# All input blocks requested at the start, and the samples' output projection in four column groups

## The diff under test

Every input block gets a place of its own (five in the second activation buffer, six in the space of the resident output weights, two in the scratch) and all 13 transfers are asked for at the start; TensorE waits for the identity matrix alone before the first transpose. In the first layer, key pieces and the first half of the values are placed between the input blocks, and the value projection is split into two halves of 128 columns in all layers. In the output projection the sample block moves to a place ahead of the last three prompt blocks, and its four column quarters go to four groups of 32 PSUM partitions of one bank, one contraction step after the other, instead of to four banks. Resident output weights and convolution state are loaded only after the input has been transposed.

```diff
 def kv_pieces(l):
-    return [(128 * l, 128)] + full_pieces(l)
+    c0 = 128 * (l + 1)
+    cut = c0 + 512 * ((NP - 128 - c0) // 512)
+    cut = cut if NT - cut <= 512 else NP - 128
+    return [(128 * l, 128)] + pieces(c0, cut) + [(cut, NT - cut)]
...
 def z_blocks(l):
-    return list(range(l + 1, NPB + 1))
+    return list(range(l + 1, NPB - 3)) + [NPB] + list(range(NPB - 3, NPB))
...
 def z_segments(l, k):
+    if z_blocks(l)[k] == NPB:
+        return [(None, list(range(16)))]
...
 def layer_order(l):
     if l == 0:
+        ready = {1: [("K", 0, 0), ("K", 1, 0)], 5: [("K", 0, 1)], 6: [("K", 1, 1)], 9: [("K", 0, 2)], 10: [("K", 1, 2)]}
+        for blk in range(NPB + 1):
+            out += [("X", blk, g) for g in range(4)]
+            out += ready.get(blk, [])
+            out += [("V", blk - 1, 0)] if blk >= 1 else []
         for kc2 in range(2):
-            out += [("K", kc2, p) for p in range(np_k)] + [("KT", kc2, 0), ("KS", kc2, 0)]
+            out += [("K", kc2, 3), ("KT", kc2, 0), ("KS", kc2, 0)]
+        out += [("V", blk, 1) for blk in range(NPB)]
...
-    out += [("V", blk, 0) for blk in range(l, NPB)]
-    out += [("VS", 0, 0), ("SC", 0, 0)]
+        out += [("V", blk, half) for half in range(2) for blk in range(l, NPB)]
+    out += [("VS", 0, 0), ("VS", 0, 1), ("SC", 0, 0)]
...
-        xst = [bufB[:, :, :].rearrange("p c m -> p (c m)")[:, 4096 * i:4096 * (i + 1)].bitcast(F32) for i in range(5)]
+        xst = ([bufB[:, :, :].rearrange("p c m -> p (c m)")[:, 4096 * i:4096 * (i + 1)].bitcast(F32) for i in range(5)]
+               + [wres[:, 2 * i:2 * i + 2, :].rearrange("p c m -> p (c m)").bitcast(F32) for i in range(6)]
+               + [scr[:, D * i:D * (i + 1)] for i in range(2)])
...
         def _(h):                                            (TensorE)
-            e.wait_ge("const_dma", 16 * 5)
+            e.wait_ge("id_dma", 16)
...
                         if first:
-                            if k >= 1:
+                            if blk == NPB:
+                                e.wait_ge("s_gated", 16 * (l + 1))
+                            elif k >= 1 and blocks[k - 1] == NPB:
+                                e.wait_ge("z_sum", 4 * (K - 2) + q + 1)
+                            elif k >= 1:
                                 e.wait_ge("z_sum", 4 * (K - 1) + q + 1)
...
+                            if blk == NPB:
+                                for q4 in range(4):
+                                    ins = h.matmul(ps[SB][q4 * 32:q4 * 32 + nrow, :], lhsT=mcols(l, kc, c_lo, nrow),
+                                                   rhs=w[:, q4 * 512:(q4 + 1) * 512], start=(kc == 0), stop=(kc == 15))
+                                continue
                             ins = h.matmul(ps[ZB[q]][0:nrow, :], lhsT=mcols(l, kc, c_lo, nrow),
...
         def _(h):                                            (ScalarE)
-            for (t, d) in ((idf, identd), (sinkbc, sinkd), (sinkrow, sinkrd), (cw, cwd), (dms, dmsd)):
+            h.dma_start(out=idf[:], in_=identd[:, :]).then_inc(sems["id_dma"], 16)
+            for blk in range(1, NPB + 1, 2):
+                h.dma_start(out=xst[blk][:, :], in_=x_from(blk)).then_inc(sems["x_dma%d" % blk], 16)
+            for (t, d) in ((sinkbc, sinkd), (sinkrow, sinkrd), (cw, cwd), (dms, dmsd)):
                 h.dma_start(out=t[:], in_=d[:, :]).then_inc(sems["const_dma"], 16)
-            for blk in range(NPB + 1):
-                c_lo, nrow = xblock(blk)
-                if blk % 2 == 1:
-                    if blk >= 5:
-                        e.wait_ge("pe_group", GR.done("X", blk - 5, 3))
-                        e.wait_ge("x_dma%d" % (blk % 5), 16 * (blk // 5))
-                    h.dma_start(out=xst[blk % 5][0:nrow, :], in_=x_from(blk)).then_inc(sems["x_dma%d" % (blk % 5)], 16)
...
         def _(h):                                            (GpSimd; masks now after the third weight)
-            h.dma_start(out=dm[:], in_=dmd.rearrange("p (t s) -> p t s", t=5)).then_inc(sems["const_pool"], 16)
-            h.dma_start(out=cmask[:], in_=cmd[:, :]).then_inc(sems["const_pool"], 16)
...
                 if i % 4 == 3 and i // 4 < NRES:
                     kc = i // 4
                     e.wait_ge("pe_z", 4 * first_block(l))
+                    e.wait_ge("pe_group", GR.done(0, "X", NPB, 3))
                     h.dma_start(out=wres[:, kc, :], in_=woutd[l * 16 + kc]).then_inc(sems["wres_dma"], 16)
```

More of the change, by code:

```diff
@@ L27 @@
 HB = (5, 3)
+SB = 7
 NRES = 12
@@ L107, in output_order @@
             if l < DEPTH - 1:
[L108 to L112, removed]
+                if z_blocks(l)[k - 1] == NPB:
+                    out += {0: [("LC", k - 2, l)], 2: [("ZT", k - 2, l)], 3: [("LC", k - 1, l)]}.get(j, [])
+                elif z_blocks(l)[k - 2] == NPB and k >= 2:
+                    out += {0: [("ZT", k - 2, l)], 1: [("LC", k - 1, l)], 3: [("ZT", k - 1, l)]}.get(j, [])
+                elif len(segs) == 8:
+                    out += {4: [("LC", k - 1, l)], 6: [("ZT", k - 1, l)]}.get(j, [])
+                elif len(segs) == 4:
+                    out += {1: [("LC", k - 1, l)], 3: [("ZT", k - 1, l)]}.get(j, [])
         out.append(("LN", k, 0))
@@ L207, in __init__ @@
                 self.at[l, kind, c, p] = n
-                scalar = kind in SCALAR_FREES or (kind == "V" and c == NPB - 1)
+                scalar = kind in SCALAR_FREES or (kind == "V" and c == NPB - 1) or (kind == "X" and p % 2 == 0)
                 if scalar:
@@ L235, in weight_table @@
         for item in ORDER[l]:
-            if item[0] not in RING or item[0] in ("SC", "UC"):
+            if item[0] not in RING or item[0] in ("X", "SC", "UC"):
                 continue
@@ L239, in weight_table @@
             name = {"KT": "K", "KS": "K", "VS": "V"}.get(kind, kind)
-            keys = [("V", 0), ("V", 1)] if name == "V" else [(name, c)]
-            for key in keys:
-                seen.setdefault(key, []).append(GR.at[l, kind, c, p])
+            seen.setdefault((name, p if name == "V" else c), []).append(GR.at[l, kind, c, p])
         for key, groups in seen.items():
@@ L280 @@
      "xb_cast", "pe_ht", "ht_copy", "kv_out", "uc_out", "cache_out"]
-    + ["w_dma%d" % i for i in range(3)] + ["x_dma%d" % i for i in range(5)]
+    + ["w_dma%d" % i for i in range(3)] + ["x_dma%d" % i for i in range(NPB + 1)]
     + ["zr_out%d" % i for i in range(2)] + ["x_in%d" % i for i in range(3)] + ["x_out%d" % i for i in range(3)])
@@ L457, in input_here @@
                 if l == 0:
-                    e.wait_ge("ring_act", 2 * (blk + 1))
-                    e.wait_ge("ring_dve", 2 * (blk + 1))
-                else:
-                    e.wait_ge("ht_copy", 2 * (first_block(l - 1) + z_blocks(l - 1).index(blk) + 1))
-            e.wait_ge("const_dma", 16 * 5)
[L464 to L475, removed]
+                    for g in range(4):
+                        e.wait_ge(*GR.free[GR.at[0, "X", blk, g]])
+                else:
+                    order = z_blocks(l - 1)
+                    e.wait_ge("ht_copy", 2 * (first_block(l - 1) + max(order.index(b) for b in order if b <= blk) + 1))
+            e.wait_ge("id_dma", 16)
             for l in range(DEPTH):
@@ L515, in _ @@
                         e.wait_ge("pt_sbuf", gs + 1)
-                        e.wait_ge(*GR.free[GR.at[l, "V", NPB - 2, 0]])
-                        e.wait_ge("v_new", 2 * l + 1)
+                        e.wait_ge(*GR.free[GR.at[l, "V", NPB - 2, 1]])
+                        e.wait_ge("v_new", 4 * l + 2)
                         e.wait_ge("gated", gs - 1 if i >= 2 else steps0)
@@ L563, in _ @@
                                            start=(first and kc == kcs[0]), stop=(final and kc == kcs[-1]))
-                            if blk == NPB and q == 3 and kc in RING_KC:
+                            if blk == NPB - 1 and q == 3 and kc in RING_KC:
                                 ins.then_inc(sems["wz_done"], 1)
                         if final:
-                            ins.then_inc(sems["pe_z"], 1)
+                            ins.then_inc(sems["pe_z"], 4 if blk == NPB else 1)
                     elif kind == "ZT":
@@ L649, in _ @@
                         e.wait_ge("z_sum", 4 * (first_block(l) - 1) + bank + 1)
-                    if kind == "SC":
+                    if kind == "X":
+                        nrow = xblock(c)[1]
+                        e.wait_ge("x_dma%d" % c, 16)
+                        for j in range(4):
+                            kc = p * 4 + j
+                            ins = h.transpose(out=ps[bank][:, j * 128:j * 128 + nrow],
+                                              in_=xst[c][0:nrow, kc * 128:(kc + 1) * 128], identity=idf[0:nrow, 0:nrow])
+                        ins.then_inc(sems["pe_group"], 1)
+                    elif kind == "SC":
                         e.wait_ge("state_dma", 16 * (l + 1))
@@ L673, in _ @@
                         s, m = xblock(c if kind == "V" else NPB)
```

(49 more changed lines are left out.)

36 lines of the change are left out of this document (15 added, 21 removed).

## The program it belongs to

```python
def combine(x, o_att, o_conv, g_att, g_conv, w_out, ln_g, ln_b):
    mix = jnp.concatenate([o_att * jax.nn.silu(g_att), o_conv * jax.nn.silu(g_conv)], axis=-1)
    out = jnp.einsum('btm,md->btd', mix, w_out)
    return layer_norm(DEEPNORM_ALPHA * x + out, ln_g, ln_b)

def reference(...):
    ...
    for l in range(DEPTH):                                   # 4 layers, D_MODEL 2048
        q, k, v, g_a, b_g, u, g_c = split_projection(xp, w_in[l])
        o_att = prompt_window_attention(q, k, v, sinks[l])   # window 128, 16 heads, 4 KV heads
        cy, c_state = causal_conv(u, conv_w[l], jnp.zeros((b, CONV_WIDTH - 1, CONV_DIM), u.dtype))
        xp = combine(xp, o_att, b_g * cy, g_a, g_c, w_out[l], ln_g[l], ln_b[l])
        ...
        q, k, v, g_a, b_g, u, g_c = split_projection(xs, w_in[l])
        o_att, k_buf, v_buf = sample_window_attention(q, k, v, cache_k[l], cache_v[l], sinks[l])
        cy, c_state = causal_conv(u, conv_w[l], state_conv[l])
        xs = combine(xs, o_att, b_g * cy, g_a, g_c, w_out[l], ln_g[l], ln_b[l])
    ...
```

## The kernel as it stood

| | before |
|---|---|
| time, median of 3 | 2918.57 us (2916.69 to 2921.92) |
| profiled execution: time | 2920.75 us |
| profiled execution: span of the slowest core | 2919.2 us (cores 2898.7 to 2919.2) |
| TensorE (PE) matmul busy | 2747.8 us, 94% |
| VectorE (DVE) busy | 1622.0 us, 56% |
| ScalarE (ACT) busy | 989.1 us, 34% |
| chain that ended last | PE 80%, DVE 9%, DMA 4%, issue 3%, ACT 3% |

### One profiled run, no edit

One profiled execution on the slowest core, in us unless ns is written; L12 is line 12 of the kernel. 1 busy time (PEld: TensorE's weight loads), 2 busy tenths in 40 slices (PEclk: granted clock), 3 DMA queues, 4 the chain that ended last, 5 costly groups with the idle time before them and its releaser, 6 DMA issues.

```text
span 2919.2 us, 53811 instructions; the slowest of 8 cores (2898.7 to 2919.2 us)
## 1 busy us (share of the span) xinstructions
PE 2747.8 (94%) x18176; PEld 1447.5 (50%) x18176; DVE 1622.0 (56%) x3936; ACT 989.1 (34%) x2742; POOL 151.3 (5%) x286
## 2 busy tenths in 40 slices
PE   2899999998999999999899999999999999999998
PEld 2654444443446555555444655555444544444443
DVE  1135655555773365565667445655567435555567
ACT  1123334443432333334433233343333233333320
POOL 0000000000000000000000000000000000000000
PEclk7899999999999999999999999999999999999999
DMA  6243333325333433433353344444353444444442
GB/s 169 75 71 56 61 63 52 66 52 117 116 132 93 80 66 55 67 66 64 57 168 132 91 83 73 71 69 72 66 160 127 97 83 80 73 74 79 93 140 105
DMA packets 60379, 256.21 MB, mean 88 GB/s; under 512 B 6992, under 2 KB 12560, under 8 KB 47616
## 3 DMA queue, kind: packets, MB, share of 16 engines
q0 software_dynamic: 43680, 145.18, 29.3%
q1 hardware_dynamic: 14976, 101.10, 9.6%
q10 hardware_dynamic: 1456, 6.49, 0.8%
HBM read 356.19 MB, written 45.78 MB: 138 GB/s over the span
## 4 chain that ended last, share of the span: by engine, by line
PE 80%; DVE 9%; DMA 4%; issue 3%; ACT 3%; DVEq 0%; ACTq 0%; POOL 0%; POOLq 0%
PE ps L450 51%; PE ps L561 17%; PE ps L677 3%; PE ps L494 2%; PE ps L507 2%; PE ps L523 2%; DMA sb_bufB<-xin 1%; DVE sb_scr L1058 1%; DVE sb_scr L1062 1%; ACT sb_scr L802 1%; PE ps L473 1%; DMA sb_bufA<-ck 1%; DMA sb_bufB<-ck 1%; PE ps L584 1%; ACT sb_Sp L731 1%
## 5 line engine op out<-in xcount | busy, mean ns | idle before, releaser
L450 PE MATMUL ps<-sb_bufA,sb_wbuf 128*128 128x512 bf16 (+5 forms) x4864 | 915.5, 345 | 12.3 <-DVE sb_bufB L1040 12.1
L450 PE MATMUL ps<-sb_bufB,sb_wbuf 128*128 128x512 bf16 (+5 forms) x4864 | 843.8, 328 | 20.2 <-DVE sb_bufA L1040 20.2
L450 PEld LDWEIGHTS ps<-sb_bufA,sb_wbuf 128*128 128x128 bf16 x4864 | 432.8, 98 | 445.1 <-issue 22.6
L450 PEld LDWEIGHTS ps<-sb_bufB,sb_wbuf 128*128 128x128 bf16 x4864 | 408.7, 98 | 418.4 <-issue 34.5
L731 ACT ACTIVATE sb_Sp<-sb_Sp,sb_negm 128x257 f32<-128x257 f32 x608 | 305.3, 504 | 676.4 <-DVE sb_negm L917 676.4
L912 DVE SCALAR_TENSOR_TENSOR sb_Sp<-sb_dm,ps 128x256 f32<-128x256 bf16 x608 | 226.8, 414 | 56.6 <-PE ps L494 56.0
L561 PE MATMUL ps<-sb_wres,sb_bufB 128*128 128x512 bf16 (+1 forms) x1056 | 250.5, 388 | 6.7 <-DVE sb_bufB L1097 4.2
L739 ACT COPY sb_PTsb<-ps 128x512 bf16<-128x512 bf16 x304 | 176.5, 581 | 212.2 <-PE ps L507 207.8
L1114 POOL DMA_DIRECT2D sb_wbuf<-win x208 | 110.1, 530 | 2473.4 <-PE ps L450 1657.4
L561 PE MATMUL ps<-sb_wres,sb_bufA 128*128 128x512 bf16 (+1 forms) x960 | 228.6, 389 | 6.9 <-ACT sb_bufB L860 6.9
L917 DVE TENSOR_REDUCE sb_negm<-sb_Sp 128x2 f32<-128x514 f32 x304 | 209.2, 688 | 42.3 <-ACT sb_Sp L727 13.2
(11 more groups left out here) (157 smaller groups left out, 2272.8 us busy)
## 6 DMA issues: line engine op xcount, KB each, us to landing
sb_wbuf<-win POOLq DMA_DIRECT2D x208, 512.0 KB, 5.2
sb_wres<-wout POOLq DMA_DIRECT2D x48, 512.0 KB, 7.7
xres<-sb_bufA SPq DMA_DIRECT2D x20, 1024.0 KB, 3.9
sb_bufB<-xres SPq DMA_DIRECT2D x18, 1024.0 KB, 5.5
sb_bufA<-xin SPq DMA_DIRECT2D x11, 1024.0 KB, 4.9
xres<-sb_bufB SPq DMA_DIRECT2D x10, 1024.0 KB, 3.9
sb_bufA<-xres SPq DMA_DIRECT2D x9, 1024.0 KB, 5.6
y<-sb_bufB SPq DMA_DIRECT2D x8, 1024.0 KB, 3.9
```

The lines of the kernel that those rows point to most:

```text
L450: ins = h.matmul(ps[bank][:, 0:n], lhsT=w[:, kc, :], rhs=hcols(l, kc, s, n), start=(kc == 0), stop=(kc == 15))
```

## Expected

The prediction took TensorE to bound the kernel, 2747.8 of 2919.2 us busy. From the profiled span: 2919 - 35 (start) - 34 (sample block) + 1.5 (end) = 2851.5, so 2851 us, range 2825 to 2882.

## Timing with the edit

The kernel now needs 2.8% less time.

The changed kernel takes 2837.58 us, the median of three (2835.82 to 2837.86), against 2918.57 us: 81 us less. The ratio of the mean times is 0.9719, with a 95% interval of 0.9697 to 0.9741. TensorE is busy for 2696.9 us, 95% of the span (2747.8 us before).

A forecast was written before the change was run, and what follows sets the result against it.

The forecast's parts named there:

- The start: Input, keys and values of the first layer: 64.8 us of waits fall to 30 us, a gain of 35 us.
- one pool of 64.8 us: TensorE's waits before 151.9 us: 22.8 us for constants and 42.0 us for input; not all of it can go.
- 12 us for the first blocks: Wait that stays at the start while the first input blocks land, estimated at about half of the present start wait.
- 18 us for weights: Wait allowed at the start for the value weights, sharing transfers with the input, and the fourth weight, awaiting its buffer.
- 87.1 us of work, which the change keeps: First layer's keys and values end at 151.9 us; less 64.8 us of waits, this work stays, moved between input blocks.
- The sample block: In each output projection, 64 products fall from 15.0 to some 4 us; less 2.5 us, 8.5 us gained, four times: 34 us.
- four products into two column halves: Profile reading: these take 0.30 us where four full ones take 0.39, so four column groups should need about a quarter.
- VectorE's debt: Same per-block normalisation in the sample block's shorter slot: VectorE falls behind and 2.5 us a layer is taken back.
- The tail: At the kernel's end a 128-row block is normalised and stored last, not 16 rows: 1.5 us more.
- The prediction's way to a slower kernel: Groups run one after another, VectorE stalls following blocks, early keys and values wait for weights: 2928 us; chance of slower 0.02.

## Afterwards

### Why the prediction was right, and where its terms were off

**The main cause: the input asked for at once.** The start shrank from 150.6 to 111.6 us on the median core, 39.0 of the 80.4 us. ScalarE had issued the request for every odd block from the same stream of instructions in which it casts the transposed blocks, so each request stood behind casts of the block ahead of it. SyncE's requests for the even blocks waited too, for a free buffer, but all six waits of TensorE for input stood ahead of an odd block, and the even one behind it followed without a wait. With the requests of both put back (input transposed before the keys, TensorE waiting for the identity matrix alone), the first stage took 146.3 instead of 111.0 us and the kernel 2874.6 instead of 2837 us. The prediction read this from the waits for input, 42.0 us, and from ScalarE's first request for input at 25.75 us, and forecast 35 us. (The prediction says that block 0 was transposed by then; 12 of its 16 transposes were.)

**Of what the start gives, one share was placed wrongly.** The prediction counted the 22.8 us of waiting for constants beside the 42.0 us for input as one pool of 64.8 us, of which 30 us would stay: 12 us for the first blocks and 18 us for weights. 32.3 us did stay: 12.3 us for the identity matrix and a first block, 16.8 us for weights, and 3.2 us for ScalarE, which the sum did not have. But the two waits are not independent: with the wait for constants shortened and the requests as before, the start was only 4.3 us shorter, since the transposes then waited 16.9 us for the next block, where they had waited 6.3 us.

**The step that failed: "87.1 us of work, which the change keeps".** The prediction took the time at which the first layer's keys and values end, 151.9 us, less 64.8 us of waits, for work that stays as it is. On the slowest core of the changed kernel the same point comes at 112.0 us with 32.3 us of waits: 79.7 us of work, 7.4 us less. The waits fell by 32.5 us (34.8 us forecast), so it is the shorter work by which the start gained more than forecast. The 192 transposes of full input blocks account for it. They held TensorE for 36.4 us before and 14.2 + 12.3 + 2.1 = 28.6 us after (groups by line, busy us, mean ns; before, then after):

```profile
L473 PE MATMUL ps<-sb_idf,sb_bufB 128*128 128x128 f32 x192 | 36.4, 372 | 65.4 <-DMA sb_bufB<-xin 42.0 <-DMA sb_dms<-dms 22.8 <-ACT sb_bufA L708 0.4
```

```profile
L661 PE MATMUL ps<-sb_idf,sb_bufB 128*128 128x128 f32 x80 | 14.2, 345 | 15.5 <-DMA sb_idf<-ident 9.6 <-ACT sb_bufA L813 3.2 <-DMA sb_bufB<-xin 2.7
L661 PE MATMUL ps<-sb_idf,sb_wres 128*128 128x128 f32 x96 | 12.3, 275 | 0.0
L661 PE MATMUL ps<-sb_idf,sb_scr 128*128 128x128 f32 x16 | 2.1, 275 | 0.0
```

The granted clock is the reason. In the start before it was 0.55 to 0.85 in the stretches between 24 and 80 us, with a wait of 5 to 9 us ahead of each pair of blocks (a mix of its levels, 2.4 GHz, shown as 1.00, and 1.2 GHz). From 44 to 110 us of the changed kernel, with the long waits over, it was 1.00. A pair of blocks, 32 transposes, took 6.60 us before, in a stretch with a clock of 0.66, and 4.19 us at 1.00 in the kernel that transposes all input first:

```profile
47.47 6.60 PE L473 MATMUL ps<-sb_idf,sb_bufB 128*128 128x128 f32 x32 [8.87 <-DMA sb_bufB<-xin]
```

The same stretch in both kernels (from:to in us, length, busy time of PE, PEld, DVE, ACT and POOL, then the granted clock; before, then after):

```profile
48.00:56.00 8.00, 6.07 (x31) 5.83 (x29) 2.76 (x4) 2.35 (x4) 0.00 (x0) 0.66 0.51 137
```

```profile
48.00:56.00 8.00, 8.00 (x64) 5.63 (x63) 3.35 (x6) 2.35 (x4) 0.00 (x0) 1.00 1.00 294
```

**Keys and values between the input blocks gain nothing.** With all input transposed first and the keys and values behind it, the first stage took 111.0 us and the kernel 2836.4 to 2837.6 us, the same as the changed kernel. The transfers ended at about 56 us, the transposes at 62.3 us, and 49 us of products followed. In the changed order TensorE waits for weights among the blocks instead, and the products placed there only make up for it.

**The sample block: right, and for the stated reason.** The column groups overlap, as the prediction read from four products into two column halves: 64 products of 16 rows went from 13.9 us to 3.6 us in a layer (about 4 us forecast). The 15.0 us that the prediction set against it held 1.07 us of transposes of another block, which the change keeps. With the block put back to the end of the layer and its quarters into four banks, the output projections went back to 191.0, 174.0, 160.1 and 141.2 us, from 182.8, 165.4, 150.7 and 136.2 us, and the kernel to 2863.5 to 2868.6 us from 2837.6 us. Moving the block without the groups gave nothing (2865.0 and 2868.2 us). The groups without the move gave 2853.8 and 2855.7 us: VectorE then had two normalisations to do behind the last full block, the tail grew from 12.5 to 19.0 us and the next layers' keys started with waits.

**VectorE's debt: about right in sum, wrong by layer.** The prediction took back 2.5 us in each layer, because VectorE has the same normalisation to do in a shorter time. The products saved 10.3 us a layer and the output stages shrank by 10.2, 10.0, 7.7 and 5.0 us, so 0.1, 0.3, 2.6 and 5.3 us were given back. In sum that is 32.9 us gained against 34 us forecast, and this closeness is in part luck: 11 us a layer were forecast for the products and 10 us of giving back in all, where 10.3 us and 8.3 us were measured. (These are differences of stage lengths.) In layers 1 to 3 no product of the output projection waited for VectorE's normalisation. There TensorE waited for ScalarE's casts of a normalised block; in the third layer of the changed kernel (start us, us, engine, line, operation):

```profile
2186.58 0.61 PE L590 MATMUL ps<-sb_identb,sb_qbuf 128*128 128x128 bf16 x8 [0.54 <-ACT sb_qbuf L763]
...
2187.62 0.61 PE L590 MATMUL ps<-sb_identb,sb_qbuf 128*128 128x128 bf16 x8 [0.44 <-ACT sb_qbuf L763]
```

These are 1.0 of the 2.6 us; the cause of the rest is open. In the last layer TensorE does wait for VectorE (same kernel, same columns):

```profile
2790.76 2.73 DVE L974 SCALAR_TENSOR_TENSOR sb_bufB<-sb_bufB,sb_rstd,sb_scr 16x512 f32<-16x512 f32 x4 [0.17 <-DVE sb_rstd L970]
...
2793.52 1.29 DVE L945 SCALAR_TENSOR_TENSOR sb_bufB<-sb_bufB,ps 128x512 f32<-128x512 f32 x2
...
2794.36 4.30 PE L567 MATMUL ps<-sb_wres,sb_bufA 128*128 128x512 bf16 x12 [2.99 <-DVE sb_bufB L945]
```

VectorE is still with the 16 rows of the sample block until 2793.5 us, so TensorE finds its bank unread and waits 2.99 us; the 12 products behind the wait then take 4.30 us at a granted clock of 0.63, where 2.75 us at 1.00 is usual. The two together are 4.5 of the 5.3 us.

**A term that was missing.** The key and value stages of layers 2 to 4 shrank by 8.6 us, which the prediction put at nothing, although the split of the values into halves is part of the change. The value projection now does the first half of the columns for all blocks before the second, so its second weight is needed later; the wait for it, 8.0 us over three layers on the slowest core before, is gone. With the halves paired again in those layers the stages grew by 6.7 us and the kernel took 2841.0 and 2845.0 us. Most of the remaining 1.9 us is the granted clock, which in the third layer's stage was 0.96 on seven cores before, on three with the halves paired again and on none in the changed kernel.

**The tail** grew by 1.3 us (1.5 us forecast). The sum came out at 81 us instead of the 68 us between 2918.57 us and the forecast 2851 us: on the median core 8.6 us more from the missing term and 4 us more from the start. The slowest core before also stood some 10 us above the median core, and the slowest after 7 us.

The prediction's way to a slower kernel (2928 us, of which it gives no sum) had three conditions: groups that run one after another, stalls behind VectorE, and waits for weights as long as those for input had been. The first did not come, the second is seen in the last layer alone (4.5 us), and the third came to 16.8 us, where input had cost 42.0 us.

### What to carry to other kernels

A transfer that an engine asks for from its own stream of work is asked for no sooner than that work allows (here block 1 only at 25.75 us, and 35.3 us of the start in all). So look at when each request was issued before looking at bandwidth, and ask early if there is room to land it. Once the transfers ended soon enough here, work threaded between them gained nothing (111.6 and 111.0 us). Waits that follow each other must not be added up: shortening the first can lengthen the next, here from 6.3 to 16.9 us. And waits can cost more than their length, when the granted clock falls behind them (32 transposes: 6.60 us against 4.19 us). A block with few rows takes as long to normalise as a full one (2.73 and 2.74 us for one of its steps), so when its products get cheap, put it where other products can cover the normalisation: here that was worth 16 to 18 us.

### What the runs showed of the hardware

Four products that write to different 32-partition groups of one bank ran fully side by side: the first 48 take 2.77 us in 12 sets of four, as long as 12 single products of 512 columns (2.75 us). All 128 contraction rows were in use. The Trainium skill ("TensorE: Matmul & The Clock Gate", "Part 3: Packing small matmuls — row/col tiling") lists a measured 2.38 times for three column tiles. Here four, in a stream of 64 products, gave 13.9 / 3.6 = 3.9 times, nearly the full factor, and for such a stream this measurement decides.

Transfers asked for together shared the rate: with all input outstanding, the second of three weights landed 29.7 us and the third 39.6 us after the span's start, where one weight takes 5.3 us from request to landing in the median of this kernel's 208. The Trainium skill ("DMA: Bandwidth & Descriptors", "Queues, rings and completion order") says that each transfer engine takes turns between the queues that have work, and this trace agrees. From 20 to 39 us the queue of the weights (q0) and the two queues of the input moved nearly the same number of packets, 283 to 289, although a packet of the weights was half as large (queue: packets, MB, share of the transfer engines' time):

```profile
q1 hardware_dynamic: 289, 2.11, 35.2%
q0 software_dynamic: 284, 0.99, 33.3%
q10 hardware_dynamic: 283, 2.06, 32.0%
```

VectorE's step on two quarters of the sample block (16 rows) took 1.38 us, on two quarters of a full block (128 rows) 1.29 us; the last step of the normalisation took 2.73 us for 16 rows and 2.74 us for 128. Fewer rows made these steps no shorter.
